# First stage of a mixer and cross-attention block: gc and xa of three channel blocks per row group, row tiles in order on one queue, a small halo, and the root of the norm on ScalarE and VectorE

### What is the reference?

```python
def rms_norm(x, g):
    y = x * rsqrt(mean(x * x, axis=-1) + EPS)
    return y * g

def mixer_sublayer(h, w_in, conv_w, gm_ln_g, gm_ln_b, gm_ws, gm_bs, w_out):
    proj = h @ w_in                                  # (B, S, 7*1024)
    gb, gc, xa, za, u, v, zb = split(proj)           # 1024 columns each
    a = gb * causal_depthwise_conv(gc * xa, conv_w)  # width 3, along the sequence
    a = a * silu(za)
    bo = chunked_spatial_gating(gelu(u), gelu(v), gm_ln_g, gm_ln_b, gm_ws, gm_bs)
    bo = bo * silu(zb)
    return concatenate([a, bo], axis=-1) @ w_out

h = rms_norm(x, norm_mix_g)
x = x + mixer_sublayer(h, ...)
h, m = rms_norm(x, norm_x_g), rms_norm(mem, norm_mem_g)
x = x + memory_cross_attention(h, m, w_q, w_kv, w_xo)
return rms_norm(x, norm_final_g)
```

### What does the change do?

The first stage now takes gc and xa of j = 0, 1, 2 for one row group before the next (24 groups), and then za and gb of the three blocks (24 groups). The groups of j = 0 are partly cut into pieces of one row tile (8 matmuls of 128 columns), each waiting for that tile alone. All row tiles go in order on SyncE's queue, each from the fifth on after an earlier one has landed, and each of the first seven weight blocks is issued after a certain row tile has landed. The norm's root is a ScalarE Sqrt and a VectorE reciprocal. The gain row is loaded as 4 KB and spread over the partitions by two matmuls. The halo arrives as 128x16 and is normed apart. The diff, cut:

```diff
-NXS = 12
+NXS = 13
+STAGE = list(range(5, 16)) + [1, 2]
-GROUPS = [(kind, 0, tg) for tg in range(4) for kind in ("gc", "xa", "za", "gb")]
-for _j in range(1, 8):
-    if _j == 3:
+GROUPS = [(kind, j, tg) for tg in range(4) for j in range(3) for kind in ("gc", "xa")]
+GROUPS += [(kind, j, tg) for j in range(3) for tg in range(4) for kind in ("za", "gb")]
+for _j in range(3, 8):
+    if _j == 4:
         GROUPS += [(kind, c, 0) for kind in ("k", "vt") for c in range(8)]
...
-BLOCKS = [("gc", 0), ("xa", 0), ("za", 0), ("gb", 0)]
-for _j in range(1, 8):
+BLOCKS = [(kind, j) for j in range(3) for kind in ("gc", "xa")]
+BLOCKS += [(kind, j) for j in range(3) for kind in ("za", "gb")]
+for _j in range(3, 8):
...
-ON_ACT = [i for i in NORM if i < 17 and i % 4 in (0, 3)]
+ON_ACT = [1, 5, 9, 13]
...
+        def pe_piece(e, kind, j, tg, tt):
+            bi = BNO[kind, j]
+            slot = bi % NSLOT
+            if tt == 0:
+                if tg == 0:
+                    e.wait_ge(s_wb[slot], 16 * (bi // NSLOT + 1))
+                pe_bank(e, (kind, j, tg))
+            there, val = back_of(4 * tg + tt)
+            e.wait_ge(there, val)
+            ps = psf[GNO[kind, j, tg] % 3]
+            lo = 2 + (4 * tg + tt) * 128
+            for k in range(8):
+                ins = e.matmul(out=ps[:, tt * 128:(tt + 1) * 128], lhsT=wblk[:, slot, k, :], rhs=hT[:, k, lo:lo + 128],
+                               start=(k == 0), stop=(k == 7))
+            if tt == 3:
+                ins.then_inc(s_mm, 1)
...
         def pe_prog(e):
-            e.wait_ge(s_ident, 16)
-            for i in (0, 1, 2, 3, 16):
-                pe_transpose(e, i)
-            for tg in range(4):
-                done = NORM[:NORM.index(4 * tg + 3) + 1]
-                e.wait_ge(s_hTa, n_act(done))
-                e.wait_ge(s_hTd, n_dve(done))
-                pe_group(e, "gc", 0, tg)
-                pe_group(e, "xa", 0, tg)
...
-                pe_group(e, "za", 0, tg)
...
-                pe_group(e, "gb", 0, tg)
+            e.wait_ge(s_const, 4)
+            e.wait_ge(s_grow, 16)
+            for cg in range(2):
+                e.matmul(out=psf[cg][:, :], lhsT=ones32[0:1, :], rhs=grow[0:1, cg * 512:(cg + 1) * 512],
+                         start=True, stop=True).then_inc(s_gp, 1)
+            e.wait_ge(s_gmixb, 2)
+            e.wait_ge(s_idb, 1)
+            pe_transpose(e, 0)
+            pe_transpose(e, 1)
+            pe_transpose(e, 2)
+            pe_piece(e, "gc", 0, 0, 0)
+            pe_piece(e, "gc", 0, 0, 1)
+            pe_transpose(e, 3)
+            pe_piece(e, "gc", 0, 0, 2)
+            for tt in range(3):
+                pe_piece(e, "xa", 0, 0, tt)
+            pe_piece(e, "gc", 0, 0, 3)
+            pe_piece(e, "xa", 0, 0, 3)
+            pe_group(e, "gc", 1, 0)
+            pe_group(e, "xa", 1, 0)
+            pe_transpose(e, 4)
+            pe_transpose(e, 5)
+            pe_group(e, "gc", 2, 0)
+            pe_piece(e, "gc", 0, 1, 0)
+            pe_piece(e, "gc", 0, 1, 1)
+            pe_transpose(e, 6)
+            pe_group(e, "xa", 2, 0)
...
+            for tg in (1, 2):
+                if tg == 2:
+                    for tt in range(4):
+                        pe_piece(e, "gc", 0, 2, tt)
+                    pe_group(e, "xa", 0, 2)
+                    for j in range(3):
+                        pe_halo(e, j)
+                pe_group(e, "gc", 1, tg)
+                pe_transpose(e, 4 * tg + 4)
+                pe_group(e, "xa", 1, tg)
+                pe_transpose(e, 4 * tg + 5)
+                pe_group(e, "gc", 2, tg)
+                pe_transpose(e, 4 * tg + 6)
+                pe_group(e, "xa", 2, tg)
+                pe_transpose(e, 4 * tg + 7)
...
+            for j in range(3):
+                for tg in range(4):
+                    pe_group(e, "za", j, tg)
+                    pe_group(e, "gb", j, tg)
...
         def act_square(e, i):
...
+            if i < 16:
+                e.wait_ge(s_sq, n + 1)
+                e.activation(out=tms[:, n - 1:n], in_=ss[:, n - 1:n], func=AF.Sqrt, scale=1.0 / D,
+                             bias=epsb[:, :]).then_inc(s_sd, 1)
...
         def dve_hn(e, i):
...
+            if i < 16:
+                e.wait_ge(s_sd, n)
+                e.reciprocal(out=rs[:, n - 1:n], in_=tms[:, n - 1:n]).then_inc(s_rs, 1)
+                e.wait_ge(s_rs, n)
...
         def pool_prog(e):
-            e.dma_start(out=ident[:], in_=ident_d).then_inc(s_ident, 16)
...
-            pool_blocks(e, 0, 5)
...
+            for bi, i in ((0, 0), (1, 1), (2, 3), (3, 4), (4, 5), (5, 6), (6, 9)):
+                e.wait_ge(s_x[i], 16)
+                pool_blocks(e, bi, bi + 1)
...
         def sp_x(e, i):
             if i < 16:
+                if i >= 4:
+                    e.wait_ge(s_x[i - 2 if i < 8 else i - 3], 16)
                 if i >= NXS:
                     e.wait_ge(s_hn, NPOS[i - NXS])
                 e.dma_start(out=xst(i), in_=x_d[i * 128:(i + 1) * 128, :]).then_inc(s_x[i], 16)
...
         def sp_prog(e):
-            sp_x(e, 0)
-            e.dma_start(out=gmixb, in_=gmixb_d).then_inc(s_gmixb, 16)
-            for i in (2, 16, 4, 6):
+            e.dma_start(out=grow[0:1, :], in_=gmix_d).then_inc(s_grow, 16)
+            e.dma_start(out=ident32, in_=ident_d).then_inc(s_ident, 16)
+            for i in range(4):
                 sp_x(e, i)
+            e.dma_start(out=xh.rearrange("p k t -> p (k t)"), in_=xh_d).then_inc(s_xh, 16)
+            e.dma_start(out=gmix8[:], in_=gmix8_d).then_inc(s_gmix8, 16)
+            for i in range(4, 16):
+                sp_x(e, i)
```

More of the change, by code:

```diff
@@ L197, in build_program @@
         ngm = ar.alloc([2, 16], F32)
+        epsb = ar.alloc([1], F32)
+        gmix8 = ar.alloc([8], F32)
+        xh = ar.alloc([8, 2], F32)
+        sqh = ar.alloc([8, 2], F32)
+        xhg = ar.alloc([8, 2], F32)
+        hsum = ar.alloc([2], F32)
+        hroot = ar.alloc([2], F32)
+        hrs = ar.alloc([2], F32)
         ss = ar.alloc([19], F32)
@@ L230, in xst, with yrow, haloat @@
         def xst(i):
-            s = i % NXS if i < 16 else -(i - 15)
-            return mixT[:, 4 + s, :].bitcast(F32)
+            return mixT[:, STAGE[i % NXS if i < 16 else i - 14], :].bitcast(F32)
+        def yrow(j):
+            if j == 2:
+                return mixT[:, 3:5, :].rearrange("p j n -> p (j n)")[:, 0:2050]
+            return ybuf[:, j % 2, :]
+        def haloat(j):
+            return 4 * j if j < 3 else 0
         def tbank(i):
@@ L293, in ringno, with pairno, haloes @@
             return 4 * j + tg
+        def pairno(j, tg):
+            return KNO["gc", j, tg] - 1
+        def haloes(j):
+            return max(1, j - 1)
         def head(m):
@@ L333, in pe_group, with pe_hsum @@
             ins.then_inc(s_mm, 1)
-        def pe_halo(e, j):
-            if j > 0:
-                e.wait_ge(s_gch, j)
-            for kind, off in (("gc", 0), ("xa", 2)):
+        def pe_piece(e, kind, j, tg, tt):
[14 more added lines that the diff above has]
+                ins.then_inc(s_mm, 1)
+        def pe_hsum(e):
+            e.wait_ge(s_const, 4)
+            e.wait_ge(s_hs, 1)
+            e.matmul(out=psf[3][:, 16:18], lhsT=ones32, rhs=hsum[:], start=True, stop=True).then_inc(s_hm, 1)
+        def pe_halo(e, j):
+            if j == 0:
+                e.wait_ge(s_hh, 1)
+            if j >= 3:
+                e.wait_ge(s_gch, haloes(j - 1))
+            c = haloat(j)
+            for kind, off in (("gc", c), ("xa", c + 2)):
                 slot = BNO[kind, j] % NSLOT
@@ new lines, in pe_prog @@
+            pe_group(e, "gc", 2, 0)
[3 more added lines that the diff above has]
+            pe_group(e, "xa", 2, 0)
+            pe_piece(e, "gc", 0, 1, 2)
+            pe_piece(e, "xa", 0, 1, 0)
+            pe_transpose(e, 7)
+            pe_piece(e, "xa", 0, 1, 1)
+            pe_piece(e, "xa", 0, 1, 2)
+            pe_piece(e, "gc", 0, 1, 3)
+            pe_piece(e, "xa", 0, 1, 3)
+            pe_hsum(e)
+            for tg in (1, 2):
[13 more added lines that the diff above has]
+                pe_transpose(e, 4 * tg + 7)
@@ new lines, in pe_prog @@
+            for tt in range(4):
+                pe_piece(e, "gc", 0, 3, tt)
+            pe_group(e, "xa", 0, 3)
+            for j in (1, 2):
+                pe_group(e, "gc", j, 3)
+                pe_group(e, "xa", j, 3)
+            for j in range(3):
+                for tg in range(4):
+                    pe_group(e, "za", j, tg)
+                    pe_group(e, "gb", j, tg)
+                if j == 1:
+                    pe_transpose(e, 17)
+                    pe_transpose(e, 18)
+            for j in range(3, 8):
+                if j == 4:
@@ L681, in act_prog @@
         def act_prog(e):
[L682 to L685, removed]
+            e.wait_ge(s_const, 4)
+            e.activation(out=sqj[:, 1, 0:1], in_=epsb[:, :], func=AF.Sqrt).then_inc(s_sq, 1)
             e.wait_ge(s_sq, 1)
         def act_main(e):
```

(187 more changed lines are left out.)

112 lines of the change are left out of this document (42 added, 70 removed).

### What did one profiled run look like?

How to read it: one execution, slowest core, us unless ns; L and a number is a source line. 1 busy time by engine, 2 the same in 40 slices (tenths; PEclk the granted TensorE clock), 3 DMA queues, 4 the chain that set the end, 5 groups by cost and what they waited for, 6 DMA issues and landing times.

```text
span 700.8 us, 11281 instructions; the slowest of 8 cores (698.7 to 700.8 us)
## 1 busy us (share of the span) xinstructions
PE 664.5 (95%) x3488; PEld 319.0 (46%) x3488; DVE 369.9 (53%) x815; ACT 282.5 (40%) x592; POOL 194.1 (28%) x299
## 2 busy tenths in 40 slices
PE   1679999999999999999999999999999999999995
PEld 0335444744444444554444444444444444444442
DVE  1467564326447365433356667764555555555555
ACT  2575132423223222322377777763233324333443
POOL 3354341203031231201056675670010101010101
PEclk9999999999999999999999999999999999999999
DMA  8961689500347851407366030035244344444412
GB/s 222 261 227 31 79 122 151 88 1 1 60 59 124 117 90 35 76 0 103 64 90 93 0 61 16 2 66 176 53 119 130 97 130 104 123 106 121 122 29 120
DMA packets 56953, 64.25 MB, mean 92 GB/s; under 512 B 33472, under 2 KB 39616, under 8 KB 56896
## 3 DMA queue, kind: packets, MB, share of 16 engines
q0 software_dynamic: 17776, 27.59, 26.6%
q1 hardware_dynamic: 38256, 32.80, 16.4%
q10 hardware_dynamic: 864, 3.15, 1.3%
HBM read 75.13 MB, written 8.39 MB: 119 GB/s over the span
## 4 chain that ended last, share of the span: by engine, by line
PE 92%; DMA 2%; DVE 2%; issue 1%; POOL 1%; ACT 0%; POOLq 0%; SPq 0%; DVEq 0%; ACTq 0%
PE ps L331 46%; PE ps L417 16%; PE ps L461 8%; PE ps L389 8%; PE ps L440 8%; DMA sb_mixT<-x 2%; PE ps L354 2%; PE ps L312 1%; PE ps L376 1%; PE ps L368 1%; PE ps L403 1%; DVE sb_regB L775 1%; PE ps L341 0%; POOL sb_regB L1032 0%; POOL sb_regB L1035 0%
## 5 line engine op out<-in xcount | busy, mean ns | idle before, releaser
L331 PE MATMUL ps<-sb_regA,sb_regB 128*128 128x512 bf16 x1536 | 348.2, 381 | 0.0
L331 PEld LDWEIGHTS ps<-sb_regA,sb_regB 128*128 128x128 bf16 x1536 | 147.4, 97 | 170.7 <-issue 5.1
L587 ACT ACTIVATE sb_regB<-ps 128x512 bf16<-128x512 f32 x112 | 66.7, 596 | 121.2 <-PE ps L331 106.4
L417 PE MATMUL ps<-sb_wout,sb_mixT 128*128 128x512 bf16 x512 | 113.1, 379 | 0.0
L1056 POOL TENSOR_TENSOR sb_mixT<-sb_mixT,sb_regB 128x512 bf16<-128x512 bf16 x32 | 36.8, 1151 | 175.9 <-DVE sb_regB L827 171.3
L417 PEld LDWEIGHTS ps<-sb_wout,sb_mixT 128*128 128x128 bf16 x512 | 50.0, 98 | 60.0
L587 ACT ACTIVATE sb_mixT<-ps 128x512 bf16<-128x512 f32 x64 | 38.2, 597 | 92.0 <-PE ps L331 92.0
L799 DVE TENSOR_TENSOR sb_regB<-ps,sb_regB 128x512 bf16<-128x512 f32 x32 | 22.1, 691 | 86.1 <-PE ps L331 86.1
L820 DVE SCALAR_TENSOR_TENSOR sb_regB<-sb_regB,sb_convw 128x512 bf16<-128x512 bf16 x64 | 63.8, 997 | 7.0 <-DVE sb_regB L820 0.5
L440 PE MATMUL ps<-sb_regB,sb_regA 128*128 128x512 bf16 x256 | 58.0, 379 | 0.0
L461 PE MATMUL ps<-sb_regB 128*128 128x512 bf16 x256 | 57.9, 379 | 0.0
(11 more groups left out here) (86 smaller groups left out, 602.4 us busy)
## 6 DMA issues: line engine op xcount, KB each, us to landing
sb_regB<-w_in POOLq DMA_DIRECT2D x48, 256.0 KB, 7.5
sb_regA<-x SPq DMA_DIRECT2D x16, 512.0 KB, 4.1
out<-sb_regA SPq DMA_DIRECT2D x16, 512.0 KB, 2.6
sb_mixT<-x SPq DMA_DIRECT2D x10, 512.0 KB, 17.6
sb_wout<-w_kv POOLq DMA_DIRECT2D x4, 1024.0 KB, 17.5
sb_wout<-w_out POOLq DMA_DIRECT2D x4, 1024.0 KB, 12.5
sb_mixT<-x ACTq DMA_DIRECT2D x6, 512.0 KB, 17.9
sb_wout<-w_qt POOLq DMA_DIRECT2D x1, 2048.0 KB, 19.9
```

The costliest lines, as they stand in the source:

```text
L331: ins = e.matmul(out=ps[:, :], lhsT=wblk[:, slot, k, :], rhs=hT[:, k, 2 + tg * 512:2 + (tg + 1) * 512], start=(k == 0), stop=(k == 7))
L417: ins = e.matmul(out=psf[S1B[cg]][:, :], lhsT=mixT[:, jc, t * 128:(t + 1) * 128], rhs=wout[:, jc, cg * 512:(cg + 1) * 512], start=(n == 0) ...
L587: e.activation(out=out, in_=psf[n % 3][:, 0:width], func=func).then_inc(s_of[g[0]], 1)
```

### How long did it take before?

| what | before |
|---|---|
| median of 3 runs | 703.07 us (702.46 to 725.49) |
| the profiled execution's own time | 702.41 us |
| its span (slowest core) | 700.8 us |
| spans of the 8 cores | 698.7 to 700.8 us |
| PE busy in the span | 664.5 us (95%) |
| DVE, ACT, POOL busy | 369.9, 282.5, 194.1 us |
| chain that ended last | PE 92%, DMA 2%, DVE 2%, issue 1%, POOL 1% |
| mean granted TensorE clock | 0.993 to 0.995 of full speed |

### What was expected?

TensorE was taken to bound the kernel once its input is there, idling only at the start; -12.7 us of idle time, some -4 of slow time and +1 of added work made about -16, so 687 us, between 682 and 694.

### Faster or slower?

Run time went down by 1.5%.

| what | before | after |
|---|---|---|
| median | 703.35 us (4 runs) | 692.42 us (4 runs, 691.77 to 693.73) |
| ratio, with 95% interval | 1 | 0.9851 [0.9838, 0.9863] |
| span of the profiled execution | 700.8 us | 691.0 us (cores 687.0 to 691.0) |
| PE busy | 664.5 us (95%) | 668.4 us (97%) |
| DVE, ACT, POOL busy | 369.9, 282.5, 194.1 us | 379.8, 283.4, 176.1 us |

The time fell by 1.5%, some 10.5 us. (Two runs were disturbed, one of 725.49 us of the kernel before and one of 833.02 us in experiment 3: the medians take them in, the ratios leave them out.) First the stretches of the kernel before once more, cut where its first transpose starts (13.2 us) and where 24 projection groups are done (85.6 us); the columns are those of the earlier trace rows.

The account below looks back on a forecast made before the run.

Parts of the forecast that it names:

- the forecast of more than 2%: Whole kernel: faster by over 2%, chance 0.68; within 2% 0.29, slower 0.03.
- TensorE is bound only at the start; 27.7 us of idle time are all there is.: Start, up to 71.4 us: 27.7 us of TensorE idle time and a slow beginning are all the change can reach.
- The loads are the cause, and in order they land sooner.: First loads: issued in order, three tiles and a block land by about 9 us, pieces start at some 14 us.
- At 242 GB/s the blocks cost TensorE 3 us; 15 us of idle time stay.: First stage: idle falls from 27.7 to about 15 us, 12 ahead of the pieces and 3 for the seven blocks.
- Of the slow time at the start some 4 us come back.: Early matmuls and transposes, slower than full pace before: some 4 us of that slow time come back.
- The strict order of VectorE and ScalarE may hold up a bank in each row group.: Row groups, strongest counter-case: a late tile holds a PSUM bank, 4 us in each of four, ending near 703 us.
- -12.7 of idle time: First stage: TensorE idle time falls from 27.7 to about 15 us, minus 12.7.
- +1 of added work: TensorE work added by the pieces, the two gain matmuls and halos: 1 us.

Follow-up runs that it names:

- experiment 3: The changed kernel with gc and xa of channel block 0 as whole groups of 512 rows instead of one-tile pieces: 697.59 us, ratio 0.9907 to the kernel before.

### Why the change brought 10.5 us and not 16

The prediction was a fall from 703 to 687 us, with 682 to 694 as the range. The change brought 692.4 (ratio 0.9851 [0.9838, 0.9863]). The direction was right and so was the main mechanism, less idle time of TensorE while the first loads come in, and the range held the time; the size was 1.5 times too large, and by it the forecast of more than 2% missed.

**Main cause.** TensorE bounds this kernel everywhere but in the first stage, where it waits for rows of x. With the change, work on them starts earlier and with fewer bytes ahead of it: 24 projection groups are done at 75.5 us and not at 85.6, and the rest lasts as long as before (615.5 and 615.2 us). Two parts of the change were shown to carry most of it, the first by undoing it alone, the second by loads of the same size:

- Pieces of one row tile. With whole groups of four row tiles in their place the kernel took 697.6 us, 3.9 us more by the ratios to the kernel before: the first projection matmul went from 15.9 to 21.2 us, and each row group opened with about 1.1 us of waiting for the copy of its last tile.
- One megabyte less to load at the start (the broadcast gain and the padded halo). With two loads of 512 KB put back among the first row tiles it took 3.4 us more by the ratios, and the last wait for a weight block ended 4.2 us later.

Together some 7 of the 10.5 us, if they add up, which no run showed. The remaining 3 us weren't divided: the root without GpSimd, the six groups for each row group and all tiles in order on one queue weren't tried alone. The traces show what the first two may have done. Of the idle time before, 5.2 us (1.09, 2.52 and 1.59) lay between 36 and 49 us, and there the chain of waits passes VectorE and GpSimd and no load (start, us, what):

```profile
42.20 1.15 POOL sb_mixT L1056
43.43 0.20 POOL sb_regB L1032
43.77 0.55 POOL sb_regB L1035
44.48 1.29 DVE sb_regB L775
46.11 0.62 PE ps L312 x8
```

GpSimd's roots (L1032 and L1035) stood behind its product of the convolution (L1056), and VectorE waited 16.2 us for roots in the first 110 us. After, from 37.4 us on TensorE had no wait until the first stage was over.

**"TensorE is bound only at the start; 27.7 us of idle time are all there is."** Right. Nothing was given back later.

**"The loads are the cause, and in order they land sooner."** Half right. Before the change the chain of waits is in a load up to 16.5 us, the halo tile landed at 22.6, and squares, roots, scalings and transposes fill the rest up to the first group at 27.3; the 5.2 us behind it were the order of VectorE and GpSimd, as said. A paced load did land sooner (7.5 us for a row tile, 21.3 without the pacing), but this brought no time: with the waits of the loads on earlier tiles taken out altogether the kernel took 692.4 us, the same. On the slowest core the first transpose then came at 14.5 and not 11.1 us, and the later waits for blocks were gone instead. The bytes counted, and so did the place of the blocks among the tiles (below); the order of the tiles themselves wasn't tried. The Trainium skill, DMA: Bandwidth & Descriptors, "Queues, rings and completion order", says that each DMA engine goes round the queues it has work for, packet by packet. The trace agrees: with tiles and blocks issued at once the first row tile was squared at 7.5 to 11.2 us on the eight cores (median 8.5), paced at 6.4 to 8.4 (median 7.3).

**"At 242 GB/s the blocks cost TensorE 3 us; 15 us of idle time stay."** The recorded idle time ahead of 75.5 us is 14.2 us, against the 15 of the forecast, and that is luck. For 3.75 us of TensorE's busy time ahead of its first transpose are the two gain matmuls, in which it would otherwise have waited too. So time without projection work fell from 27.7 to 17.9 us, by 9.8 and not 12.7. The rate was 216 GB/s from 11.1 to 32.7 us and not 242, and the blocks of channel block 2 were issued behind tiles that TensorE needed later: with four blocks issued earlier the kernel took 690.1 us, 2.3 to 3.0 us less.

**"Of the slow time at the start some 4 us come back."** This is the step that failed. In the kernel before, the slow time between the first transpose and the end of the 24 groups is 7 us: 72.4 us, less 14.5 idle, less 50.8 for the same work at full pace (24 groups of 1.73, 19 transposes of 0.45, two halos of 0.38). In the changed kernel it is again 7: 64.4, less 6.8, less 50.4. TensorE starts earlier, but on work with gaps, and again at half pace. Curing most of it would not have helped: up to 32.4 us the chain of waits passes loads alone, and on all eight cores TensorE waits for a weight block behind the slow matmuls. The last 1.5 us or so do count. On two cores the matmuls behind the wait for the weight block of gc of channel block 2 ran at full pace, and from the end of that wait to the last gc piece of the stage it took 30.7 us; on three others, the slowest core among them, they ran slowly and it took 32.2. One core of each kind, core 1 and core 6:

```profile
30.60 1.89 PE L369 MATMUL ps<-sb_regA,sb_regB 128*128 128x512 bf16 x8 [1.43 <-DMA sb_regB<-w_in]
61.31 1.95 PE L386 MATMUL ps<-sb_regA,sb_regB 128*128 128x128 bf16 x32
...
32.74 2.60 PE L369 MATMUL ps<-sb_regA,sb_regB 128*128 128x512 bf16 x8 [3.60 <-DMA sb_regB<-w_in]
64.93 1.95 PE L386 MATMUL ps<-sb_regA,sb_regB 128*128 128x128 bf16 x32
```

With idle matmuls put into the waits the kernel was no faster (0.9855 [0.9836, 0.9874]); they restored the pace on some cores only and cost some 0.6 us themselves, so this rules out a gain of 4 us and not one of 1.5. A duration on the bounding engine was counted as time on the path.

**"The strict order of VectorE and ScalarE may hold up a bank in each row group."** This did not happen. On the slowest core, in the 42.8 us from 32.7 to 75.5 TensorE was busy for 42.7.

In sum: forecast -12.7 of idle time, -4 of slow time, +1 of added work; measured -9.8, about 0, and about -0.4 of work at full pace (50.8 to 50.4), which is the -10.1 us of the first stage. The work fell because three transposes left the stretch (the halo tile's, and two of the memory that now come later), which is more than the pieces and the further halos add.

### What carries over to other kernels?

While an engine waits for the first loads, count the bytes that have to land before it can run without a gap, and take away bytes. Here, spacing the loads out only moved the waits about, and moving a load forward brought something where one that was needed soon stood behind one needed late. Cut the first work to the size in which its input arrives. And before slow or busy time of the bounding engine goes into a sum, see in the chain of waits that it lies behind the last wait for a load, or else that wait takes it back.

### What did the runs show of the hardware?

- The granted clock read 1.00 in windows where TensorE ran at half pace: 16 matmuls of 128 columns took 1.91 us at 15.9 us, 32 took 1.95 at 51.5 us. The Trainium skill, TensorE: Matmul & The Clock Gate, "Wait — 56ns, not 53.3ns?", gives 106.7 ns for a matmul of 128 columns at 1.2 GHz and 55.6 at 2.4. By that the trace's 1.95 us for 32 (61 ns each) is the upper level and its 4.84 us for 48 the lower one (101 ns each). Only from 30 to 40 us, behind the wait of 3.6 us, did the row of the window say 0.83. The durations of like matmuls tell the level more surely here than the clock column does.
- With all eight cores loading, a core got 216 GB/s while its DMA engines were busy for 0.97 of the time, and 322 GB/s from 40 to 50 us at 0.96, when row tiles came and the last of the early weight blocks had been issued at 35.3 us. Busy DMA engines don't mean a fixed rate.
- The Sqrts among the squares and copies of ScalarE cost no further table load in the first stage: there is one of 1.28 us at the start, and the next is at 77.3 us, ahead of the first Silu.
